# Second query layer ahead of the key and value tiles, and own tokens picked by 64 one-hot columns

## What was changed

The eight own query tiles stand ahead of the four key and value tiles in the ring's order. The own tokens are picked by 8 + 8 products of 64 columns (32 plain one-hot, 32 scaled by the row's factor), the first eight between the two halves of the turns, the others after them. The own query layer runs in the middle of the latent layer, and the query chain's steps between the key and value layers. Odd chunks of the layer's input are shifted by ScalarE into SBUF first. Three `stay_warm` calls of this stretch go, and so does the one between the turns. The orders of ScalarE and VectorE follow, and some banks change.

```diff
-T_KV2 = T_FFN + 3 * FC
-T_Q2 = T_KV2 + N_KV2
-T_OUT2 = T_Q2 + N_Q2
+T_Q2 = T_FFN + 3 * FC
+T_KV2 = T_Q2 + N_Q2
+T_OUT2 = T_KV2 + N_KV2
...
+def splits_to(t):
+    return t if t <= T_Q2 else min(max(t - N_Q2, T_Q2), N_SPLIT)
...
@@ ScalarE @@
             log_exp_tables()
-            high_to(T_KV2 + 2)
             rows_factors(1)
+            high_to(T_KV2 + 2)
...
+                    if c % 2:
+                        if c >= 4:
+                            act.wait_ge(s["x_low_set"], X_KV2 + c - 3)
+                        nc.scalar.activation(silu_sb[:, c // 2 % 2, :], turned(c), ACT.Identity, bias=shift, scale=scale).then_inc(s["shifted_set"], 1)
+                        act.wait_ge(s["shifted_set"], c // 2 + 1)
+                        nc.scalar.activation(x_high[:, c, 0:N2], silu_sb[:, c // 2 % 2, :], ACT.Copy).then_inc(s["x_high_set"], 1)
...
+            nc.scalar.activation(own_resid[:, :, :], picked[:, :, 0:OWN], ACT.Copy).then_inc(s["own_resid_copied"], 1)
+            high_to(T_KV2 + 3)
+            evacuate_kv2(KV_ROPE)
+            factors((own_rstd, bank[4][:, 0:OWN], OWN, QR_C * P), (rstds[1], bank[7][:, 0:N2], N2, P))
+            high_to(T_KV2 + 4)
+            evacuate_kv2(KV_K)
...
@@ TensorE @@
+            def pick_own(half):
+                for c in range(DC):
+                    ins = nc.tensor.matmul(picked[:, c, :], resid[:, half, c * P:(c + 1) * P], own_rows[:, half, :],
+                                           start=(half == 0 and c == 0), stop=(half == 1 and c == DC - 1))
+                if half:
+                    ins.then_inc(s["own_picked"], 1)
             stay_warm(bank[7], 3)
             turn_rows(1, 0)
-            stay_warm(bank[1], 1)
+            pick_own(0)
             turn_rows(1, 1)
-            for j in (KV_LATENT, KV_ROPE, KV_K):
-                layer(bank[KV2_BANKS[j]], T_KV2 + j, N2, X_KV2 if j == 0 else None)
-                if j == 0:
...
-                    for c in range(DC):
-                        for half in range(2):
-                            ins = nc.tensor.matmul(bank[5][:, c * OWN:(c + 1) * OWN], resid[:, half, c * P:(c + 1) * P], rows[:, half, :],
-                                                   start=(half == 0), stop=(half == 1))
-                    ins.then_inc(s["own_picked"], 1)
-            sum_squares(bank[6][:, 0:N2], [own_squares_sb[:, 0, 0:N2]])
...
+            pick_own(1)
...
-            layer(bank[KV2_BANKS[KV_V]], T_KV2 + KV_V, N2)
...
-            for c in range(DC):
-                own_layer(T_Q2 + c, c, own_h, [bank[4], bank[7][:, N2:]], WIDE_Q)
-            stay_warm(bank[3], 1)
-            pe.wait_ge(s["wide_q_set"], 2)
-            fold(bank[5], wide_q, range(Q_CHUNKS)).then_inc(s["q_folded"], 1)
-            stay_warm(bank[3], 1)
...
+            def own_queries():
+                pe.wait_ge(s["own_h_set"], 1)
+                for c in range(DC):
+                    own_layer(T_Q2 + c, c, own_h, [bank[4], bank[5]], WIDE_Q)
+            layer(bank[KV2_BANKS[KV_LATENT]], T_KV2 + KV_LATENT, N2, X_KV2, own_queries)   # own_queries before chunk 4
+            pe.wait_ge(s["wide_q_set"], 2)
+            fold(bank[6], wide_q, range(Q_CHUNKS)).then_inc(s["q_folded"], 1)
+            layer(bank[KV2_BANKS[KV_ROPE]], T_KV2 + KV_ROPE, N2)
...
+            pe.wait_ge(s["own_resid_copied"], 1)
+            layer(bank[KV2_BANKS[KV_K]], T_KV2 + KV_K, N2)
...                        # rot32, q_up (32 products), v_up (2)
+            layer(bank[KV2_BANKS[KV_V]], T_KV2 + KV_V, N2)
...                        # rot64, rot32 of q_mla, k_up_t
             own_scores(0)
             own_scores(1)
...
+            own_scores(2)
+            own_scores(3)
-            stay_warm(bank[3], 1)
             own_turn_probs(0)
             own_turn_probs(1)
             pe.wait_ge(s["v2_set"], 1)
-            own_scores(2)
-            own_scores(3)
             own_attend(0)
...
@@ VectorE @@
-            low_to(T_KV2 + 2)
...
+                        # per half, ahead of set_diag, when k is 1:
+                        nc.vector.tensor_scalar(own_rows[:, half, OWN:2 * OWN], own_rows[:, half, 0:OWN], out_stats[:, 1, half, 5:6], None, ALU.mult)
...
             add_outputs(1)
+            low_to(T_KV2 + 2)
...
+            for c in range(4):
+                kv_remainder(c)
+            dve.wait_ge(s["own_picked"], 1)
+            step(nc.vector.tensor_tensor(own_h[:, :, :], picked[:, :, OWN:2 * OWN], over_tokens(scale_a, DC), ALU.mult))
+            settle()
+            nc.vector.tensor_tensor(own_h[:, :, :], own_h[:, :, :], over_tokens(shift_a, DC), ALU.add).then_inc(s["own_h_set"], 1)
+            for c in range(4, DC):
+                kv_remainder(c)
```

More of the change, by code:

```diff
@@ L113 @@
 R_KV2 = R_VT + N_V1
-KV2_BANKS = (3, 0, 1, 2)
+KV2_BANKS = (3, 0, 1, 6)
 X_QK1, X_OUT1 = 0, 4
@@ L222, in backwards, with cat_zero @@
     return bass.AP(a.tensor, a.offset + step * (n - 1), list(a.ap[:-1]) + [[-step, n]])
+def cat_zero(a):
+    return np.concatenate([a, np.zeros_like(a)], -1)
 def second_constants(core):
@@ L631, in high_to @@
             def high_to(t):
-                for u in range(next_high[0], min(t, T_Q2)):
+                for n in range(next_high[0], splits_to(t)):
+                    u = tile_of(n)
                     act.wait_ge(landed[u % RING], 16 * (u // RING + 1))
[L635 to L638, removed]
+                    if n >= HIGHS:
+                        act.wait_ge(s["tile_used"], tile_of(n - HIGHS) + 1)
+                    nc.scalar.activation(w_high[:, n % HIGHS, :], ring[:, u % RING, :], ACT.Copy).then_inc(s["high_set"], 1)
+                next_high[0] = max(next_high[0], splits_to(t))
             def evacuate(t, dst, src, scale=1.0):
@@ L790, in _ @@
                 for c in group:
-                    nc.scalar.activation(x_high[:, c, 0:N2], turned(c), ACT.Identity, bias=modv[:, c:c + 1],
-                                         scale=modv[:, DC + c:DC + c + 1]).then_inc(s["x_high_set"], 1)
+                    scale, shift = modv[:, DC + c:DC + c + 1], modv[:, c:c + 1]
+                    if c % 2:
[4 more added lines that the diff above has]
+                        nc.scalar.activation(x_high[:, c, 0:N2], silu_sb[:, c // 2 % 2, :], ACT.Copy).then_inc(s["x_high_set"], 1)
+                    else:
+                        nc.scalar.activation(x_high[:, c, 0:N2], turned(c), ACT.Identity, bias=shift, scale=scale).then_inc(s["x_high_set"], 1)
@@ L925, in split_tile, with layer @@
             def split_tile(t):
-                pe.wait_ge(s["low_set"], t + 1)
-                return w_high[:, t % HIGHS, :], ring_low[:, t % RING, :]
-            def layer(b, t, n, new_input=None):
+                n = splits_to(t)
+                pe.wait_ge(s["low_set"], n + 1)
+                return w_high[:, n % HIGHS, :], ring_low[:, t % RING, :]
+            def layer(b, t, n, new_input=None, halfway=None):
                 high, low = split_tile(t)
                 for c in range(DC):
+                    if halfway is not None and c == DC // 2:
+                        halfway()
                     if new_input is not None and (new_input or c % 2 == 0):
@@ L1180, in weights_of, with kv2_evacuated @@
                 return small_sb[:, at:at + n]
-            stay_warm(bank[3], 1)
-            pe.wait_ge(s["rstd_set"], 2)
-            sum_squares(bank[6][:, N2:N2 + OWN], [own_squares_sb[:, 1, c * OWN:(c + 1) * OWN] for c in range(QR_C)])
+            def own_queries():
+                pe.wait_ge(s["own_h_set"], 1)
+                for c in range(DC):
+                    own_layer(T_Q2 + c, c, own_h, [bank[4], bank[5]], WIDE_Q)
+            def kv2_evacuated(j):
+                pe.wait_ge(s["proj_evacuated"], R_KV2 + j + 1 - N_QK1)
@@ L1186, in _ @@
+            layer(bank[KV2_BANKS[KV_LATENT]], T_KV2 + KV_LATENT, N2, X_KV2, own_queries)
+            pe.wait_ge(s["wide_q_set"], 2)
+            fold(bank[6], wide_q, range(Q_CHUNKS)).then_inc(s["q_folded"], 1)
+            layer(bank[KV2_BANKS[KV_ROPE]], T_KV2 + KV_ROPE, N2)
+            sum_squares(bank[7][:, 0:N2], [own_squares_sb[:, 0, 0:N2]])
+            sum_squares(bank[4][:, 0:OWN], [own_squares_sb[:, 1, c * OWN:(c + 1) * OWN] for c in range(QR_C)])
             pe.wait_ge(s["own_q_set"], 2)
-            nc.tensor.matmul(bank[5][:, N2:N2 + 4 * OWN], cst2("rot64"), own_q[:, 0:4, :].rearrange("p c n -> p (c n)"),
+            nc.tensor.matmul(bank[5][:, 0:4 * OWN], cst2("rot64"), own_q[:, 0:4, :].rearrange("p c n -> p (c n)"),
@@ L1188, in _ @@
                              start=True, stop=True).then_inc(s["rot_done"], 1)
-            pe.wait_ge(s["proj_evacuated"], R_KV2 + KV_V + 1 - N_QK1)
-            pe.wait_ge(s["latent_set"], 1)
+            pe.wait_ge(s["own_resid_copied"], 1)
+            layer(bank[KV2_BANKS[KV_K]], T_KV2 + KV_K, N2)
+            kv2_evacuated(KV_ROPE)
```

(107 more changed lines are left out.)

80 lines of the change are left out of this document (28 added, 52 removed).

## The computation

```python
h = modulate(rmsnorm(x), sh_a, sc_a)          # rmsnorm(x) * (1 + scale) + shift, D = 1024
proj = h @ w_in[l]
qa, ka, va, q_lat, kv_lat, k_rope_raw = jnp.split(proj, IN_SPLITS, axis=-1)   # 512,128,128,256,128,32
o_a = windowed_gqa(qa, ka, va, swa_sink[l])
q  = (rmsnorm(q_lat, q_norm) @ w_q_up)        # 8 heads x (64 + 32 rotary)
kv = (rmsnorm(kv_lat, kv_norm) @ w_kv_up)     # 8 heads x (64 + 64)
# softmax(q k^T) v with rotary parts
...
mixed = jnp.concatenate([rmsnorm(o_a, out_norm_swa[l]), rmsnorm(o_b, out_norm_mla[l])], axis=-1)
x = x + g_a[:, None, :] * (mixed @ w_out[l])
...                                            # then 16 experts of 16384 per head are fetched and applied
```

## Baseline

| what | value |
| --- | --- |
| time, median of 3 runs | 549.55 us (549.5 to 550.2) |
| the profiled execution | time 549.86 us, span 548.1 us (slowest core; cores 537.9 to 548.1) |
| PE busy, DVE busy, ACT busy | 81%, 62%, 36% of the span |
| last row diagonal set, second half of the turns begins | 349.25 us |
| latent tile's products | 352.29 to 357.9 us |
| rope tile's products begin, K tile's end | 363.2, 370.6 us |
| first own score maximum's work begins, turned probabilities begin | 386.55, 390.70 us |
| own attention of the second block done, ScalarE copies it | 400.42 us |

### One profiled run, no edit

How to read it: one execution, slowest core, us unless ns; L and a number is a source line. 1 busy time by engine, 2 the same in 40 slices (tenths; PEclk the granted TensorE clock), 3 DMA queues, 4 the chain that set the end, 5 groups by cost and what they waited for, 6 DMA issues and landing times.

```text
span 548.1 us, 7660 instructions; the slowest of 8 cores (537.9 to 548.1 us)
## 1 busy us (share of the span) xinstructions
PE 444.8 (81%) x3002; PEld 348.6 (64%) x3002; DVE 338.6 (62%) x706; ACT 197.9 (36%) x389; POOL 77.1 (14%) x115
## 2 busy tenths in 40 slices
PE   6799998899999999999999999899988602222245
PEld 2579986666799999999999998696534300000002
DVE  0866878762879787787787855733422895434442
ACT  2653226874574534524435345612311210000001
POOL 2400110000301111110100000400000451442100
PEclk9599999999999999999999999879769856566566
DMA  8999978000899999999996653886612499999970
GB/s 218 334 239 311 295 241 304 1 2 27 273 330 342 341 310 337 345 313 337 323 311 206 193 188 118 254 306 193 207 44 111 136 319 328 347 340 343 337 300 11
DMA packets 32884, 134.50 MB, mean 245 GB/s; under 512 B 3952, under 2 KB 4336, under 8 KB 28496
## 3 DMA queue, kind: packets, MB, share of 16 engines
q0 software_dynamic: 14704, 71.60, 39.7%
q1 hardware_dynamic: 18000, 62.35, 35.4%
q10 hardware_dynamic: 144, 0.06, 0.1%
HBM read 133.84 MB, written 0.16 MB: 244 GB/s over the span
## 4 chain that ended last, share of the span: by engine, by line
PE 70%; DMA 13%; DVE 7%; ACT 3%; issue 3%; POOL 2%; POOLq 0%; DVEq 0%; ACTq 0%
PE psum L1066 15%; PE psum L937 12%; PE psum L939 11%; PE psum L938 11%; DMA front_rows<-experts,expert 7%; DMA back_rows<-experts,expert 5%; PE psum L1159 3%; PE psum L1320 3%; PE psum L1038 2%; PE psum L1024 2%; PE psum L1165 2%; DMA line_consts<-const 2%; PE psum L898 2%; POOL front_rows L590 1%; PE psum L1140 1%
## 5 line engine op out<-in xcount | busy, mean ns | idle before, releaser
L937 PE MATMUL psum<-x_high,w_high 128*128 128x256 f32 (+1 forms) x528 | 152.7, 289 | 4.8 <-DVE x_low L1384 3.4
L939 PE MATMUL psum<-x_high,ring_low 128*128 128x256 f32 (+1 forms) x528 | 150.5, 285 | 0.0
L938 PE MATMUL psum<-x_low,w_high 128*128 128x256 f32 (+1 forms) x528 | 150.3, 285 | 0.0
L1347 DVE TENSOR_TENSOR ring_low<-ring,w_high 128x1024 fp32r<-128x1024 f32 x96 | 116.8, 1221 | 7.9 <-ACT w_high L637 7.9
L937 PEld LDWEIGHTS psum<-x_high,w_high 128*128 128x128 f32 x528 | 101.6, 192 | 9.9 <-issue 6.4
L637 ACT ACTIVATE w_high<-ring 128x1024 fp32r<-128x1024 f32 x96 | 98.6, 1054 | 14.9 <-PE psum L939 12.9
L938 PEld LDWEIGHTS psum<-x_low,w_high 128*128 128x128 f32 x528 | 101.7, 193 | 0.8
L939 PEld LDWEIGHTS psum<-x_high,ring_low 128*128 128x128 f32 x528 | 101.4, 192 | 0.0
L1320 PE MATMUL psum<-front_rows,weighted 128*32 128x512 f32 x80 | 20.7, 1004 | 49.9 <-DVE weighted L1826 49.9
L776 ACT ACTIVATE silu_sb<-psum 128x256 f32<-128x256 f32 x22 | 8.5, 387 | 98.2 <-PE psum L939 98.2
L1367 DVE CUSTOM_DVE_ANT_0 ada_later<-ada_later,cond 128x1024 f32<-128x1024 f32 x36 | 43.9, 1222 | 0.0
(11 more groups left out here) (280 smaller groups left out, 634.4 us busy)
## 6 DMA issues: line engine op xcount, KB each, us to landing
ring<-weights SPq DMA_DIRECT2D x110, 512.0 KB, 9.6
ada_later<-w_ada POOLq DMA_DIRECT2D x36, 512.0 KB, 9.7
ada_slots<-w_ada POOLq DMA_DIRECT2D x12, 512.0 KB, 9.0
late<-weights POOLq DMA_DIRECT2D x12, 512.0 KB, 14.2
ring<-weights_q SPq DMA_DIRECT2D x8, 384.0 KB, 4.1
bias<-bias_line POOLq DMA_DIRECT2D x3, 512.0 KB, 12.0
small_sb<-small POOLq DMA_DIRECT2D x1, 1536.0 KB, 13.5
x_in<-x_t SPq DMA_DIRECT2D x4, 272.0 KB, 8.6
```

The costliest lines, as they stand in the source:

```text
L937: nc.tensor.matmul(b[:, 0:n], cut_cols(high, c), xh, start=(c == 0), stop=False)
L938: nc.tensor.matmul(b[:, 0:n], cut_cols(high, c), xl, start=False, stop=False)
L939: ins = nc.tensor.matmul(b[:, 0:n], cut_cols(low, c), xh, start=False, stop=(c == DC - 1))
L1347: nc.vector.tensor_tensor(ring_low[:, u % RING, :], ring[:, u % RING, :], w_high[:, u % HIGHS, :].bitcast(F32), ALU.subtract).then_inc(s[" ...
```

## On the chip

Faster: a run takes 1.4% less time than it did.

| what | before | after |
| --- | --- | --- |
| time, median of 4 runs | 549.52 us (547.55 to 550.2) | 542.16 us (538.95 to 542.52) |
| the profiled execution: time; span of the slowest core | 549.86; 548.1 us | 542.01; 539.3 us |
| mean span of the eight cores | 542.6 us | 537.1 us |

The ratio is 0.9859, 95% interval 0.9814 to 0.9904: faster by 1.4%. Some executions of a kernel fall in a slower state, with one die at a lower clock; times and ratios in this document are of the others.

What follows compares the result with a forecast made beforehand. It took the nearly all-TensorE chain from the last row diagonal to the end of own attention as the bound; gains of about 10.5 us less 5 of costs, called about 6 net, gave 543.5 us, range 538.5 to 549.

Steps and rivals of the forecast that it cites:

- The picking saves about 4 us: TensorE's chain: 32 picking products, 5.14 us, leave; eight of the 16 replacing them stay, about 1.3 us; saves about 4.
- Two fillers: TensorE's chain after the last row diagonal: fillers of 1.06 and 0.94 us go, saving another 2 us.
- The own query layer moves into the latent layer's waits: Own query layer, 2.75 us, fills the latent layer's waits for VectorE's remainders; credited 2 us.
- Scores 2 and 3 ahead of the first softmax: Own attention: scores 2 and 3 issued before the first probabilities are turned fill the softmax wait, saving 2 to 3 us.
- The splits of the latent and rope tiles delay the layer's input: ScalarE and VectorE: two splits each, 1.05 and 1.22 us apiece, precede the modulation; the layer's input comes 2 to 3 us later.
- The K tile waits behind the late tiles: K tile loaded near 357 us among late tiles; TensorE waits 1 to 3 us, plus perhaps 1 at half clock.
- The way to the slower side: Latent and rope tiles land late, K and V each stall TensorE 4 to 5 us at half clock: about 552 us; slower 0.10.

## Looking back

### Why the prediction was right in size, and which of its steps missed

The prediction was 543.5 us (538.5 to 549), faster with a chance of 0.84; measured were 542.16 us and a ratio of 0.9859. The main cause: the picking of the core's own tokens, 16 one-hot products of 32 columns and two more that stood alone in TensorE's chain between the latent and rope tiles (the first two of the four key and value weight tiles), became 16 products of 64 columns between and behind the turns of the rows to columns, where TensorE has time. With this part alone the kernel before ran at a ratio of 0.9856 (0.9823 to 0.9889), and the stretch from the last row diagonal to the own attention fell from 49.3 to 43.5 us, against 43.4 with the whole change. That the forecast came within 1.3 us of the measured time is in part luck, as several of its terms missed and the misses cancelled.

- **The picking saves about 4 us.** Right in kind, too small: alone it gave 5.8. The prediction read 32 records as 32 products of 0.16 us; they are 16 (two records each). It left 1.3 us for the eight products behind the turns; with the early picking alone they took about 2 us, but in time in which the latent layer waits for its input, so they were in no core's chain (in the whole change they are, on the three cores whose clock is at half during the turns). And it left out the clock: before, all eight cores ran at a clock of 0.50 to 0.61 in the 4 us that begin 12 us after the last diagonal, behind the start of the picking; with the early picking alone that slice is at full clock on all eight. That is why the old picking took 5.14 us on the slowest core and 3.57 us on one where the clock fell only behind it, and why the rope tile's products ran at 0.21 in place of 0.12 us. The count is part of the gain: cut into 32 products of 32 columns the early picking had a stretch of 46.0 us, as 16 of them take 3.81 us and no longer fit between the turns.
- **Two fillers (products of ones whose result nobody reads) of 1.06 and 0.94 us go, another 2 us.** This step failed. Put back into the changed kernel they made the stretch 2.0 us shorter (43.4 to 41.5), not longer. They ran while the K tile, the third of the four, was on its way (the wait ahead of K's products fell from 3.5 to 1.4 us), and K's products then ran at full clock, 3.1 us in place of 4.6. Their removal won nothing and cost 2.
- **The own query layer moves into the latent layer's waits, 2 us.** No run isolates it, but the traces bound it: the latent layer ended 9.0 us after the last diagonal before and 11.2 us after the change, with the 2.8 us of own query products inside (means of eight cores). So the move won about 0.6 us, less than credited, even with the later input of the layer counted against it.
- **Scores 2 and 3 ahead of the first softmax, 2 to 3 us.** Right in kind, too small: with these products put back behind it the stretch grew by 3.8 us (43.4 to 47.2), as the clock then falls during the softmax on all eight cores and they run at 1.01 us a group in place of 0.57.
- **The splits of the latent and rope tiles delay the layer's input by 2 to 3 us.** This step missed. On core 5 after the change ScalarE began them at 347.33 us, as soon as the last row factor was done, when the second half of the turns had not started; the first chunk of the layer's input (x_high) began 1.6 us after the start of the last diagonal, against 0.9 on core 7 before. The delay was 0.7 us, while TensorE was still at the turns with the picking to follow; the last remainder of the input (x_low) ended 8.7 to 8.9 us after the last diagonal in place of 8.2 to 8.3. No run tells the splits from ScalarE's new shift of the odd chunks here.
- **The K tile waits behind the late tiles, 1 to 3 us, and half clock, 1 us.** Right in mechanism, undersized. The wait is 2.7 to 4.7 us on the eight cores, mean 3.5, and part of K's products run at 1.2 GHz behind it. The prediction had K's products start at 369 us, which is 20.1 us after the start of the last diagonal (348.91 us on the slowest core before); they started 19.9 us after it. What it had wrong is when TensorE would be ready: 18.1 us after the diagonal by its figures, 16.4 us in the traces. With the twelve late tiles (bulk transfers for the last layers) issued only after the own query tiles the wait vanished and the stretch fell by 4.5 us, to 38.9, the ratio to 0.9783. The same hold without the new ring order changed the stretch by 0.2 us: the wait comes from the order together with the late tiles.

So the terms missed in both directions and closed on the net: the prediction had 10.5 us of gains less 5 of costs (the middles of its own cost terms add up to 5.5), and called it about 6. By the runs, 5.8 come from the picking; what the new order wins in other places is about what it gives back at the K tile (4.5 us), since the whole change and its picking alone end within 0.1 us of each other. One such place is the softmax: with the picking alone five of eight cores fall to half clock there and have stretches of 44.4 to 44.9 us, against 41.5 to 42.2 on the other three; with the whole change none falls. The way to the slower side named the right place, K and V behind the late tiles with TensorE at half clock, but only K waited, 3.5 us in the mean, and the products of V, the fourth tile, began as soon as TensorE was free.

The clock is much of the rest. Length times (1 - granted clock), summed over the stretch, fell from 5.5 to 2.8 us with the change, and was 0.6 with the fillers back and 6.9 with the scores late: 2.2 us less and 4.1 us more than in the changed kernel, about what the stretch itself moved by (2.0 less, 3.8 more). Idle time at a low clock counts in this sum and costs nothing, so it is a guide and not an account.

### What to carry to other kernels

Before moving a layer ahead in a ring of weight tiles, write down when each moved tile's slot comes free and which bulk transfers are then out; a tile that was loaded long ahead can become the one that everything waits for, and holding back bulk transfers that are not needed yet may return the whole loss. Small products with a full set of 128 weight columns cost by their number here, not by their width (32 or 64 columns): put two uses of the same weights side by side in one product. Before dividing a group's time by its count, look at the clock in it and at how many records one product leaves. A filler is judged with the waits around it: one that ends before a long wait costs nothing and can keep the next layer at full clock, so do not count its removal as a gain.

### What the runs showed of the hardware

- A transfer issued on the ring's queue moved nothing for 3.5 to 3.8 us (eight cores) while transfers of 512 KB, twelve in all, were out on the GpSimd queue (99.5% of the engines' time on the latter from 358 to 360 us on core 5), then got near half of the engines (46.1%), and landed after 8.4 to 10.4 us. With the twelve held back its first packet came after 0.9 to 2.7 us and it landed after 3.3 to 4.9.
- Plain float32 products of 32 and of 64 columns on 128 x 128 weights take the same time, 0.24 and 0.23 us (3.81 us for 16, 1.86 for eight); the old picking's took 0.22 us each at full clock (3.57 us for 16). Each leaves two records.
- A stretch of TensorE work that is back to back in the trace can still have the clock fall: within and behind the old picking TensorE is shown busy for all 5 us from 360 to 365, at a clock of 0.50 (in the 5 us before it was busy 4.05, at 1.00). With the early picking alone that place is at 1.00. Sixteen narrow products put behind the turns moved the fall there, 5.8 to 7.8 us after the last diagonal on all eight cores; eight wide ones brought none. Whether the number, the width or the length of such a run decides is not separated.
- A wait for a transfer costs more than its length: behind the 3.5 us of idle time ahead of K's products part of them ran at 0.21 us instead of 0.12, and two fillers placed in slack ahead of the wait took the stretch's clock loss from 2.8 to 0.6 us and the stretch from 43.4 to 41.5 us.
